# A blocked scan on one core: scores in one orientation, the first level of T turned by VectorE, loads in five portions

## What was changed

The score products are made in one orientation only, b against a, in the far half of two banks. VectorE turns them in 32x32 blocks with two transposes of 128x256 into a new buffer `ba`, from which level 0 of T is copied (level 0 needs only elements within such blocks). The score products of the next tile move ahead of the level 5 product on TensorE, from behind it. The loads for a tile are issued in five portions, each behind a step of the turn before, where they were issued together.

```diff
--- before.py
+++ after.py
@@ -1224,9 +1224,9 @@
 
 SCAN_PE = [("x1", 0), ("tr0", 0), ("tr5", -1), ("uy0", -1), ("t1", 0), ("ar0", 0), ("x2", 0), ("tr1", 0), ("sa0", -1),
            ("t2", 0), ("ar1", 0), ("x3", 0), ("tr2", 0), ("k", 0), ("ys0", -1), ("t3", 0), ("x4", 0), ("tr3", 0), ("v", 0),
-           ("b", 0), ("uy1", -1), ("t4", 0), ("sa1", -1), ("x5", 0), ("tr4", 0), ("n", 1), ("t5", 0), ("ys1", -1)]
+           ("b", 0), ("uy1", -1), ("t4", 0), ("sa1", -1), ("n", 1), ("x5", 0), ("tr4", 0), ("t5", 0), ("ys1", -1)]
 SCAN_DVE = [("xm1", 0), ("t1", 0), ("xm2", 0), ("ar0", 0), ("t2", 0), ("xm3", 0), ("ar1", 0), ("st0", -1), ("t3", 0),
-            ("xm4", 0), ("rb", 0), ("t4", 0), ("xm5", 0), ("t0", 1), ("t5", 0), ("ab", 1), ("st1", -1)]
+            ("xm4", 0), ("rb", 0), ("t4", 0), ("xm5", 0), ("tb", 1), ("t0", 1), ("t5", 0), ("ab", 1), ("st1", -1)]
 SCAN_ACT = [("tt0", 0), ("tt5", -1), ("u0", -1), ("tt1", 0), ("sa0", -1), ("tt2", 0), ("k", 0), ("y0", -1), ("tt3", 0),
             ("v", 0), ("b", 0), ("u1", -1), ("sa1", -1), ("tt4", 0), ("y1", -1)]
 SCAN_POOL = [("sf0", -1), ("k2", 0), ("b2", 0), ("sf1", -1), ("ut", 1)]
@@ -1261,9 +1261,10 @@
     def parts(self, i):
         return self.a_r[:, i % 3, :, 0], self.a_r[:, i % 3, :, 1], self.k[:, i % 2], self.b[:, i % 2]
 
-    def load(self, sp, i):
-        for part, dst in zip(self.src, self.parts(i)):
-            sp.dma_start(dst, part[:, :, i * P:(i + 1) * P]).then_inc(self.loaded[i % 2], 16)
+    def load(self, sp, i, names):
+        for name, part, dst in zip("arkb", self.src, self.parts(i)):
+            if name in names:
+                sp.dma_start(dst, part[:, :, i * P:(i + 1) * P]).then_inc(self.loaded[i % 2], 16)
 
     def load_stored(self, sp, name):
 
@@ -1311,6 +1312,7 @@
     base = 0
     t = [buf(f"t{q}", columns_first, True) for q in range(2)]
     ab, x = (buf(n, both, True) for n in ("ab", "x"))
+    ba = nc.alloc_sbuf_tensor_at("scan_ba", both, F32, offset=c.w_base + 12288 + 4096)
     t_t = [buf(f"tt{q}", both, True) for q in range(2)]
     base = 20480
     turned_factor = buf("turned_factor", [P, CT, 2, TILES], True)
@@ -1367,12 +1369,16 @@
                     sp.dma_start(turned[n][q][rows[b], :, at_column], part[rows[g], :, chunk]).then_inc(loaded[q], 16)
 
             def load(i):
+
+
                 if i >= 2:
                     product(sp, "n", i - 1)
-                if i:
-                    first_in.load(sp, i)
-                for b in range(2):
-                    for n, part in (("k", src[2]), ("v", src[4]), ("b", src[3])):
+                first_in.load(sp, i, "ab")
+                product(sp, "tr1", i - 1)
+                first_in.load(sp, i, "rk")
+                for step, n, part in (("tr2", "k", src[2]), ("tr3", "b", src[3]), ("tr4", "v", src[4])):
+                    product(sp, step, i - 1)
+                    for b in range(2):
                         load_turned(i, b, n, part)
 
             def store(i):
@@ -1481,13 +1487,10 @@
             def scores(i):
 
                 first_in.wait(pe, i)
-                for turned_side in range(2):
-                    for ct in range(CT):
-                        for g, b in ((0, 0), (1, 1), (1, 0), (0, 1)):
-                            a, bb = a_r[rows[g], i % 3, ct, 0, rows[b]], b_in[rows[g], i % 2, ct, rows[b]]
-                            lhs, rhs = (bb, a) if turned_side else (a, bb)
-                            last = pe.matmul(ps[rows[b], 6 - g, (far_column if turned_side else column)(ct)], lhs, rhs, start=True,
-                                             stop=True, skip_group_check=True)
+                for ct in range(CT):
+                    for g, b in ((0, 0), (1, 1), (1, 0), (0, 1)):
+                        last = pe.matmul(ps[rows[b], 6 - g, far_column(ct)], b_in[rows[g], i % 2, ct, rows[b]],
+                                         a_r[rows[g], i % 3, ct, 0, rows[b]], start=True, stop=True, skip_group_check=True)
                 last.then_inc(products, 1)
 
             def x_products(i):
@@ -1623,13 +1626,13 @@
                 if before >= 0:
                     solved(before, 1)
                 if now:
-                    mask(pe, "t4", i)
-                    x_products(i)
-                    turn_t(i, 2)
                     copy(pe, "v", i)
                 if after < TILES:
                     scores(after)
                 if now:
+                    mask(pe, "t4", i)
+                    x_products(i)
+                    turn_t(i, 2)
                     copy(pe, "tt4", i)
                     mask(pe, "xm5", i)
                     t_products(i)
@@ -1733,6 +1736,14 @@
                 dve.tensor_tensor(state[:].rearrange("p c n -> p (c n)"), kept[:].rearrange("p c n -> p (c n)"), ps[:, 3, far],
                                   ALU.add).then_inc(masked, 1)
 
+            def turn_blocks(i):
+
+
+                mask(dve, "t0", i - 1)
+                for b in range(2):
+                    last = dve.transpose(ba[:, b].rearrange("p c n -> p (c n)"), ps[:, 5 + b, far])
+                last.then_inc(masked, 1)
+
             def first_level(i, dst, which, cut):
                 dve.copy_predicated(dst, narrow(which), ps[:, 5:7, cut].rearrange("p b (c n) -> p b c n", n=BLOCK)).then_inc(masked, 1)
 
@@ -1762,8 +1773,10 @@
                     mask_x(i, 5)
                 if after < TILES:
                     product(dve, "n", after)
+                    turn_blocks(after)
                     fill(dve, "ut", after)
-                    first_level(after, t[after % 2][:].rearrange("p c b n -> p b c n"), m.level[0], near)
+                    mask(dve, "tb", after)
+                    dve.copy_predicated(t[after % 2][:].rearrange("p c b n -> p b c n"), narrow(m.level[0]), ba[:]).then_inc(masked, 1)
                 if now:
                     add(i, 5)
                 if after < TILES:
```

## What the kernel has to compute

```python
def step(state, inp):
    r_t, w_t, k_t, v_t, a_t, b_t = inp
    sa = jnp.einsum("bhvk,bhk->bhv", state, a_t)
    state = (state * w_t[:, :, None, :]
             + sa[..., None] * b_t[:, :, None, :]
             + v_t[..., None] * k_t[:, :, None, :])
    return state, jnp.einsum("bhvk,bhk->bhv", state, r_t)
```

## The kernel as it stood

| what | us |
|---|---|
| median of three runs | 3075.01 |
| the profiled execution, its own time | 3069.22 |
| its span in the profile | 3067.4 |
| TensorE busy, share of the span | 2944.0 (96%) |
| VectorE busy | 1507.5 (49%) |
| in the scan, 353 to 377 us: TensorE, VectorE, ScalarE busy | 19.73, 9.49, 7.22 |
| in the scan, 377 to 401 us: the same | 20.41, 9.74, 7.23 |
| score products (line 1489), a against b and b against a, 256 each | 6.1 and 6.3 |
| predicated copies of level 0 into T and into ab, 8 each | 5.9 and 5.7 |

### Its profile

One profiled execution on the slowest core, in us unless ns is written; L12 is line 12 of the kernel. 1 busy time (PEld: TensorE's weight loads), 2 busy tenths in 40 slices (PEclk: granted clock), 3 DMA queues, 4 the chain that ended last, 5 costly groups with the idle time before them and its releaser, 6 DMA issues. The chain is left out here.

```text
span 3067.4 us, 48919 instructions
## 1 busy us (share of the span) xinstructions
PE 2944.0 (96%) x20526; PEld 2335.0 (76%) x20526; DVE 1507.5 (49%) x1494; ACT 770.1 (25%) x1106; POOL 1126.7 (37%) x632
## 2 busy tenths in 40 slices
PE   7999888999999999999999999999999899989999
PEld 6776777778878766788888888777887677866677
DVE  6454333334375344651614335677678433357561
ACT  5432222320011032100100001324233332357410
POOL 1331213344344412444444444412211453435552
PEclk8999999999999999999999999999999999999999
DMA  6243432442151101111111111112233534321143
GB/s 214 73 137 112 106 89 73 134 125 64 31 154 55 55 28 37 47 48 48 48 48 48 48 48 48 41 55 78 89 110 95 162 104 128 115 87 63 57 140 124
DMA packets 324921, 258.08 MB, mean 84 GB/s; under 512 B 46754, under 2 KB 285529, under 8 KB 324746
## 3 DMA queue, kind: packets, MB, share of 16 engines
q1 hardware_dynamic: 324490, 255.47, 27.8%
q10 hardware_dynamic: 256, 0.07, 0.0%
HBM read 191.79 MB, written 63.31 MB: 83 GB/s over the span
## 5 line engine op out<-in xcount | busy, mean ns | idle before, releaser
L160 POOL TENSOR_TENSOR w_hi<-w_raw,ones 128x1024 fp32r<-128x1024 f32 x162 | 391.1, 2414 | 1080.8 <-PE ps L279 800.0
L279 PE MATMUL ps<-h_hi,w_hi 128*128 128x512 f32 x2096 | 670.4, 401 | 6.6 <-POOL w_lo L176 3.7
L279 PE MATMUL ps<-h_lo,w_hi 128*128 128x512 f32 x2096 | 647.5, 390 | 0.0
L279 PE MATMUL ps<-h_hi,w_lo 128*128 128x512 f32 x2096 | 647.1, 390 | 0.0
L279 PEld LDWEIGHTS ps<-h_hi,w_hi 128*128 128x128 f32 x2096 | 392.4, 188 | 118.7 <-issue 35.7
L279 PEld LDWEIGHTS ps<-h_lo,w_hi 128*128 128x128 f32 x2096 | 394.5, 188 | 83.8
L279 PEld LDWEIGHTS ps<-h_hi,w_lo 128*128 128x128 f32 x2096 | 394.3, 188 | 82.9
L163 POOL TENSOR_TENSOR w_lo<-w_raw,w_hi 128x1024 fp32r<-128x1024 f32 x162 | 426.8, 2634 | 12.7
L176 POOL TENSOR_TENSOR w_lo<-w_raw,w_hi 128x1024 fp32r<-128x1024 f32 x30 | 73.2, 2440 | 306.1 <-ACT w_hi L171 306.1
L736 ACT CAST hid_hi<-w_raw 128x512 f32 (+1 forms) x64 | 39.7, 621 | 574.1 <-DVE w_raw L764 574.1
L279 PE MATMUL ps<-branch_hi,w_hi 128*128 128x512 f32 x512 | 162.0, 397 | 7.0 <-DVE mix_gate_a L2296 1.8
(11 more groups left out here) (506 smaller groups left out, 4205.8 us busy)
## 6 DMA issues: line engine op xcount, KB each, us to landing
w_raw<-in_w_in_dram SPq DMA_DIRECT2D x91, 512.0 KB, 4.9
w_raw<-in_w_up_dram SPq DMA_DIRECT2D x32, 512.0 KB, 4.0
w_raw<-in_w_down_dram SPq DMA_DIRECT2D x32, 512.0 KB, 3.6
kv_raw<-in_w_kv_dram SPq DMA_DIRECT2D x16, 512.0 KB, 5.3
mix_gates<-mix_sig SPq DMA_DIRECT2D x16, 512.0 KB, 3.0
mix_gate_b<-mix_gates SPq DMA_DIRECT2D x32, 256.0 KB, 3.9
mix_gates<-w_raw SPq DMA_DIRECT2D x16, 512.0 KB, 2.8
x_in<-in_x_dram SPq DMA_DIRECT2D x8, 512.0 KB, 9.5
```

The source lines that it names most:

```text
L160: pool.tensor_tensor(c.w_hi[:, s], c.w_raw[:, s], c.ones[:].unsqueeze(1).broadcast_to([P, KT, P]), ALU.mult).then_inc(c.w_rounded, 1)
L279: last = pe.matmul(o, w[:, s, k], a[:, k - offset, (half + h) * width:(half + h + 1) * width], start=(k == kts[0] and w is c.w_hi and a is ...
```

## On the chip

Run time stayed within half a per cent, down by 0.21%.

The changed kernel took 3068.73 us (median of 17 executions, 3065.85 to 3075.36) beside 3075.01 us for the kernel before, now also of 17 (3072.26 to 3085.25). The ratio is 0.9979, 95% interval 0.9973 to 0.9986: faster by 6.5 us (4.3 to 8.3).

The account below looks back on a forecast made before the run. The prediction saw eight scan tiles in a chain of about 24 us each, losing mostly TensorE idle time without a releaser. Scores and transposes at -1 us, plus 1 to 2 us saved by spreading loads, gave 3072.5 us, range 3066 to 3079.

Parts of the forecast that it names:

- within 0.2%: Whole kernel: time within 0.2% of the kernel before, chance 0.76; faster by over 0.2% had 0.16, slower 0.08.
- the load term: Scan: spreading the loads over the turn takes idle time off the instruction supply, 1 to 2 us.
- The term for scores and transposes: Eight scan tiles: fewer, earlier score products against two added VectorE transposes, sum put at -1 us.
- -0.1 to +0.4 us a turn on VectorE's path: Tile on VectorE's path: -0.97 +0.85 +0.5 is +0.4 us, against up to 0.5 us less delay from scores.
- the two transposes: VectorE, each tile: two added transposes of 128x256 take 0.8 us for the pair.
- the idle 0.97 us before the first level: VectorE, between the mask of level 5 and T's first level: 0.97 us of waiting for scores ends.
- the product of level 5: TensorE: with scores ahead of it, this product and what hangs on it begin about 0.5 us later.
- VectorE does end last at the turn's end: Turn's end: TensorE waited 0.29 us for ab, so VectorE stays last and TensorE's saved 0.5 us buys little.
- One orientation less on TensorE: TensorE: one of two groups of 32 score products goes, about 0.5 us a tile, 4 us in all.
- the sum at -1 us: Eight tiles of the scan: scores and transposes together put at -1 us.
- The way to slower: Scan: transposes cost 1.2 us, last loads too late for GpSimd's scaling; 0.7 us a tile more, about 3081 us.

## Afterwards

### Why the prediction was nearly right, and which term was too small

The kernel got faster by 6.5 us (ratio 0.9979, 0.9973 to 0.9986) where 2.5 us were forecast: 3068.73 us measured, 3072.5 us predicted, within the range of 3066 to 3079. The change clears 0.2% only just, and within 0.2% had been thought far likelier.

**Main cause.** Most of the gain is idle time of TensorE without a releaser in the profile, which fell from 16.4 to 10.3 us over the seven full turns of the scan, while the turns less this idle time stayed at 153.3 and 153.7 us. It is time in which TensorE waits for its own instructions: in both kernels and six variants of them every one of 105 such gaps of 0.3 us and more ended 2.2 to 3.0 us after the start of a 16 KB packet of the instruction queue, where chance would put about a fifth. The larger part of the fall is there because the sixteen loads of a tile no longer run back to back. With the five portions alone on the kernel before, the kernel took 0.9987 (0.9977 to 0.9998) of its time, 4.0 of the 6.5 us, with idle time 10.8 us. The rest goes with the edit of scores and transposes: with it alone, the loads together as before, the ratio was 0.9990 (0.9979 to 1.0001), 3.1 us and not clear of nothing, with idle time 13.5 us.

**The step that failed: the size of the load term.** The prediction gave the spreading 1 to 2 us. It measured 4.0 us by the times and 5.5 us of idle time by the trace (16.4 to 10.8). The sign and the place were right, and so was the cause that it named, idle time of the instruction supply. The size was guessed at a third of one row or less (6.4 us ahead of line 1505) when the same view had 17.1 us of such idle time over all lines of TensorE, and the largest pieces stood beside or right behind the loads. Leaving the loads of five tiles out made the kernel before 6.8 us faster (0.9978, 0.9965 to 0.9991), so there was more to be had than 1 to 2 us; the changed kernel without them was 12.9 us faster than the kernel before (0.9958, 0.9944 to 0.9971).

**The term for scores and transposes: its pieces were right, its sum was not.** Forecast was -0.1 to +0.4 us a turn on VectorE's path. In turns without idle time there, from the sum of level 4 to the next tile's first mask it was 1.64 + 4.30 = 5.94 us before and 2.11 + 4.04 = 6.15 us after, +0.2 us. Its pieces: the two transposes took 0.77 us (0.8 forecast); the idle 0.97 us before the first level went; the product of level 5 came 0.47 us later (0.5). VectorE does end last at the turn's end, as forecast: TensorE waited 0.47 us for `ab` there, 0.29 us before. One orientation less on TensorE is worth 0.47 us a turn (with both made at the new place the stretch ahead of level 5 was 2.58 us instead of 2.11), and the transposes that it needs take it back. But eight turns of -0.1 to +0.4 us are -0.8 to +3.2 us, and the prediction put the sum at -1 us, outside its own range; by the path it should have been a loss of about 1.6 us. What came in its place was a gain, 3.1 us in the times with this edit alone (interval from 6.5 us faster to 0.3 us slower), and it stands in idle time for instructions (13.5 us against 16.4), to which the prediction tied only the loads. So the -1 us had the right sign by luck. The Trainium skill, "VectorE: DVE Perf Modes", section "The three transpose paths", says that VectorE transposes only within 32x32 blocks. The change relies on that, and the trace has the one instruction at 128x256 twice a tile, about 0.39 us each.

**The way to slower did not come.** The transposes were not dearer than 0.78 us. The last portion of loads does come late for GpSimd, which waited for it in seven turns (20.5 us in all), but TensorE waited for GpSimd only once in the scan, 1.4 us at 318 us in the first turn, and in the kernel before it did the same (1.35 us at 317 us).

**What stays open.** How the 6.5 us divide is not firm: the portions alone gave 4.0 us and the scores and transposes alone 3.1, which add up to 7.1, but each interval is 3 us or more to either side. With the scores put behind the last level again the ratio was 0.9989, with both orientations 0.9991, some 3 to 4 us above the changed kernel's, where their stretches of the turn account for 1 and 3 us; the changed kernel was not timed beside them. Their idle time was 8.1 and 8.4 us, below the changed kernel's 10.3, so idle time does not explain that they are slower. Nor is it shown by which way data transfers hold up the instructions. The packets that were followed by a gap of 0.3 us and more took 1.11 us, the others 1.07, so it is not their own transfer; what happens ahead of a packet's start is not in the trace. The Trainium skill, "Runtime: NRT & Kernel Launch", section "Instruction fetch mechanics", says that a sequencer fetches 16 KiB blocks over a DMA queue of its own and that the cost of crossing into a new one is "mostly hidden". The trace agrees on the size (44 packets, 0.72 MB, from 305 to 500 us in both kernels), but the fetches were not hidden here, with up to 2.4 us for one; the measurement decides.

### What to carry to other kernels

In a stage of many short products, add up the idle time of TensorE that has no releaser over all lines, and see whether it stands beside a run of loads; if it does, issue the loads in portions behind steps of the turn, as late as their readers allow. That such idle time is the fetch of instructions can be seen by setting the end of each against the starts of the instruction queue's 16 KB packets, both counted from the start of the span: here every one ended 2.2 to 3.0 us after such a start. Spreading the loads cost no work here and was worth 4.0 us by itself, the edit of the arithmetic 3.1 us, not clear of nothing. A piece of work moved off TensorE (0.47 us) onto an engine that then ends last (0.77 us) gains on that path only where that engine stood idle anyway; measure the stretch in a turn without idle time before counting it.

### What was not expected of the hardware

TensorE's instruction supply is not hidden in this stage. In the scan, 16 KB packets of the instruction queue start every 4.1 us (median, kernel before), and all 105 idle times of 0.3 us and more for which the profile shows no releaser, over both kernels and six variants, ended 2.2 to 3.0 us after the start of one. Data transfers lengthen them. Of the 103 such packets that started when data packets had filled at least half of the 16 DMA engines' time over the microsecond before, 48 were followed by one of these idle times, 0.48 us of idle time a packet; of the other 197, 47, and 0.17 us a packet. In the five turns whose loads were left out in two of the runs, with the scores as before, the idle time was 14.4 us with the loads together, 10.5 in portions and 7.4 left out.

The granted clock can fall in the middle of the scan. In the kernel with the scores behind the last level, the stretches at 329 to 353 and 425 to 449 us ran partly at the lower of the two levels, 1.2 GHz instead of 2.4 (busy us of TensorE, weight load, VectorE, ScalarE, GpSimd, each with its count; granted clock; DMA share; GB/s):

```profile
329.00:353.00 24.00, 20.46 (x696) 18.01 (x700) 10.55 (x24) 6.93 (x14) 4.06 (x5) 0.93 0.32 81
353.00:377.00 24.00, 20.77 (x759) 18.42 (x752) 11.37 (x27) 7.21 (x15) 4.69 (x6) 1.00 0.33 83
...
425.00:449.00 24.00, 19.52 (x666) 17.37 (x670) 8.45 (x20) 6.84 (x14) 4.69 (x6) 0.93 0.32 83
```

The turn that holds the second took 26.20 us instead of 22 to 24. TensorE had stood idle for 2.2 us in one piece ahead of it; but the kernel before had an idle piece of 2.4 us with no fall behind it. Such falls make single turns, and single executions, poor witnesses for differences of 2 us.
